# S5 layer's end: input products before the state products, three Toeplitz matrices copied by ScalarE, four state sums on TensorE

## The chip, the core and the metric

The kernel runs on one NeuronCore of a Trainium2 chip. Five engines work in parallel, each through its own instruction stream in order: TensorE (PE, matrix products), VectorE (DVE), ScalarE (ACT), GpSimd (POOL) and SyncE (SP, which here only issues DMA transfers). They wait for each other through semaphores. SBUF is the on-chip memory of 128 partitions; PSUM has eight banks (`ps[:, 0..7, :]`, 512 fp32 columns each) into which TensorE accumulates. The metric is the device time of one execution in microseconds (us), lower is better, given as the median of the runs. A profiled execution gives a trace; its times count from the start of the span.

## The reference

The program computes two blocks of two layers each, on 512 tokens of width 1024, in fp32. The change touches only the first layer of the first block, the S5 state-space mixer, and the first product after it. Cut to that:

```python
def s5_mixer(u, lam_re, lam_im, log_dt, b_re, b_im, c_re, c_im, d, w_glu):
    dt = exp(log_dt); a = exp((lam_re + i lam_im) * dt)     # per group (64) and state (64)
    bb = coef(a, lam) * (b_re + i b_im)
    # per group g of 16 channels, over the 512 tokens:
    #   x[t] = a * x[t-1] + bb @ u[t];   y[t] = Re(c @ x[t])
    y = y + d * u
    y = gelu(y)
    ab = y @ w_glu
    return ab[..., :dm] * sigmoid(ab[..., dm:])

# first_block, layer 0
h = h + s5_mixer(rmsnorm(h), ...)
h = h + square(relu(rmsnorm(h) @ w_up)) @ w_down
h = h + sigmoid(rmsnorm(h) @ w_ple_gate) * (p[0] @ w_ple_proj)   # "proj0" is p[0] @ w_ple_proj
```

Everything else (attention, three more layers, 288 strips of weights in all) follows after it and is not touched.

## The kernel before

**Tiling of the S5 layer.** The 512 tokens are cut into 64 chunks (`NC`) of `ST` = 8 tokens. The 64 groups of 16 channels are worked in `NSL` = 8 slices of `SG` = 8 groups. A partition of the input `u` is (token in chunk, channel in group) = 8 x 16 = 128; its free axes are group and chunk. The output of a group is the sum of two products. The *input product* is `u[:, g, :]` times `T`, the group's block-Toeplitz matrix (128 x 128) of the kernel inside a chunk. The *state product* is `S[:, g, :]` (the state entering the chunk) times an output matrix made of powers of a and of c.

**Making the state.** For each slice DVE builds the input matrix `E` (`inputs(sl)`), PE transposes it (L955), ACT copies it to `ET` (L593), PE multiplies it by `u` into bank `SX` = 5 (L970), and ACT copies the result to `vsb` (`sums(sl)`, L578). SP swaps the two halves of partitions of `vsb` by two DMAs into `vsw` (L387). DVE rotates it (`scan(sl)`, L1490 to L1495: the second multiply L1492 waits for the swap), a second swap of `z2` into `zsw` follows, and `turn_back(sl)` (L1501 to L1504) writes `S` and increments `s_ready`. PE also makes the in-chunk kernel: L977, 8 products with 16 columns a slice, into banks 0 and 1; after slices 3 and 7 ACT copies a half of it to `kst` (`kernel_part`, L597), DVE adds the diagonal (`kernel_diagonal`, L1551, `kst_ready`).

**Making T.** `T` holds two halves of 32 groups, `T[:, half, lag * 16 + channel, group]`, so that the group is the innermost axis: a group's matrix is read with a step of 32 floats. A half is written by 8 DMAs, one for each lag (`toeplitz`, L340, of 32 to 256 KB). Half 0 is issued by ACT in three portions during slices 5, 6 and 7; half 1 by SP after the input `p` of proj0, when `s_ready` has reached 8.

**The end of the layer.** Groups are taken in 4 pairs of slices. DVE makes the output matrices of slice sl in `outputs(sl)`: two multiplies (L329, L330) and, for pair 3 only, an add (L334). For pairs 0 to 2 (`SUMS` = 3) the add is left out and PE does a second state product with the second matrix. Slices 0 and 1 are made between the last two scans, 2 to 7 behind the last `turn_back`. PE's order is written out:

```python
outputs_of(0); outputs_of(1); features_of(0)
outputs_of(2); features_of(1)
outputs_of(3); features_of(2)
short_strip("proj0", 0, ...)      # 8 x 3 products of 512 columns
features_of(3)
```

`outputs_of(pair)` is 16 input products (L996) and 32 (pair 3: 16) state products (L1004); each fp32 matmul is two instructions in the trace. The outputs lie in banks 0 to 3, pairs 2 and 3 reusing the banks of 0 and 1 after the gelu. `features_of(pair)` is 8 transposes (L1015) of the gelu's output into banks 6 and 7. ACT does the gelu (L634, two a pair), then the fp32r high part of the features (`feature_highs`, L640), DVE the low part (`feature_lows`, L1635). Behind that the program is a stream of *strips* of weights: SP loads `raw`, ACT rounds it to `whi` (`split_strip`, L523), POOL makes `wlo` (`low_strip`, L488, 4 pieces, from the moment when all output matrices are made, `g_ready` 8), and PE does three 512-column products for each tile (L928, L929, L930). proj0 has two strips (`Ph`, `Pl`), the glu 16 (`Bh`, `Bl`).

Of the kernel before, what the change touches and what calls it, by code (L numbers as in the profile page):

```python
# [69 lines left out]
for _name, _n in [("p0", 2), ("y", 8), ("mlp0", 8), ("hid0_0", 8), ("hid0_1", 8), ("hid0_2", 8), ("hid0_3", 8), ("gate0", 8),  # L70
                  ("kvq", 16), ("o", 8), ("p1", 2), ("mlp1", 8), ("hid1_0", 8), ("hid1_1", 8), ("hid1_2", 8), ("hid1_3", 8),
                  ("gate1", 8), ("even", 8), ("conv", 8), ("ret", 8), ("odd", 8), ("lat", 5), ("oo", 8)]:
    XT[_name] = _x
    _x += _n
# [49 lines left out]
def program(nc, a):  # L124

    with ExitStack() as top:
# [152 lines left out]
        k_out = sem("k_out")  # L279
        kst_ready, t_zero, g_ready, y_ps, yg_ready, yt_ps = (sem(n) for n in ("kst_ready", "t_zero", "g_ready", "y_ps", "yg_ready", "yt_ps"))  # L280
# [18 lines left out]
        SUMS = 3  # L299
# [41 lines left out]

        def out_place(sl):

            return (G if sl // 2 % 2 == 0 else E)[:, sl % 2, :, :]
# [5 lines left out]
        features = ps[:, SY:SZ + 1, :].rearrange("p b (t s c) -> p s c (b t)", t=ST // 2, s=2)  # L350
# [21 lines left out]
        def _(sp):  # L372
# [16 lines left out]
            for sl in range(NSL):  # L389
# [7 lines left out]
                change_over(zsw, z2, zp)  # L397

            sp.wait_ge(s_ready, NSL)
            sp.dma_start(p_raw[:, :, :], a["p"][0, :, :, :]).then_inc(in_p, 16)  # L400
            toeplitz(sp, 1, range(ST))
# [70 lines left out]
        def _(pool):  # L472
# [20 lines left out]
            for r in range(RING):  # L493
                low_strip(0, r)
# [14 lines left out]
        def _(act):  # L509
# [70 lines left out]
            def rotations(q):  # L580
# [4 lines left out]
                ch.link(nc.scalar.activation(Wc[:, gs, :], Wc[:, gs, :], ACT.Abs))  # L585
                if q == 0:
                    sums(0)
                nc.scalar.activation(Wc[:, gs, :], Wc[:, gs, :], ACT.Sin, bias=C("halfpi"), scale=-2 * PI_IN).then_inc(w_ready, 1)
# [10 lines left out]
            TOEP = {NSL // 2 + 1: range(3), NSL // 2 + 2: range(3, 6), NSL - 1: range(6, ST)}  # L599
# [6 lines left out]
            for sl in range(NSL):  # L606
# [17 lines left out]
                if sl == NSL - 2:  # L624
                    act.wait_ge(s_ready, 2)
                    split_strip(0, 0)

            def gelu(half):
# [5 lines left out]
                nc.scalar.activation(yt[:, pair % 2, :, 4 * b:4 * b + 4, :], ps[:, half % 4, :].rearrange("p (g t h) -> p t g h", g=4, t=ST),  # L634
                                     ACT.Gelu_apprx_tanh).then_inc(yg_ready, 1)

            def feature_highs(pair):

                act.wait_ge(yt_ps, pair + 1)
                nc.scalar.activation(X["B"][0][:, 2 * pair:2 * pair + 2, :].rearrange("p m (c t) -> p m c t", t=ST), features, ACT.Copy).then_inc(x_hi, 2)  # L640
                xs[0] += 2

            act.wait_ge(s_ready, NSL)
            gelu(0)
            gelu(1)
# [275 lines left out]
        def _(pe):  # L921
# [10 lines left out]
            def short_strip(name, l, per, k_tiles, x, xt, x0=0, banks=None):  # L932
# [3 lines left out]
                for q in range(per):  # L936
# [4 lines left out]
                    for k in range(k_tiles):  # L941
                        pe.wait_ge(x_lo, xt + x0 + k + 1)
# [6 lines left out]
            def transpose_inputs(sl):  # L949
                pe.wait_ge(e_ready, sl + 1)  # L950
                for half in range(2):
# [4 lines left out]
                    last.then_inc(et_ps, 1)  # L956

# [6 lines left out]
            for sl in range(NSL):  # L964
# [10 lines left out]
                for g in range(SG):  # L975
                    gg = sl * SG + g
                    last = nc.tensor.matmul(ps[:, gg // 32, gg % 32 * GH:(gg % 32 + 1) * GH], E[:, sl % 2, g, :], bC[:, 0, gg * GH:(gg + 1) * GH],  # L977
                                            start=True, stop=True)
                last.then_inc(e_used, 1)
            def out_half(pair, g, b):  # L980

                half = 2 * pair + g // 4
                return ps[64 * b:64 * b + 64, half % 4, g % 4 * P:(g % 4 + 1) * P]

            def outputs_of(pair):

                pe.wait_ge(toep[pair // 2], 16 * ST)
                if pair == 0:
                    pe.wait_ge(k_out, 2)
                for g in range(SG):  # L990
                    half = 2 * pair + g // 4
                    if g % 4 == 0 and half >= 4:
                        pe.wait_ge(yg_ready, half - 3)
# [1189 lines left out]
```

## Time and profile before

| | us |
|---|---|
| median of 3 runs | 1926.41 (1925.15 to 1927.17) |
| the profiled execution | 1925.83 |
| its span in the trace | 1923.9 |
| PE busy in the span | 1858.0 (97%) |
| stretch of the S5 layer up to PE's first product of the glu | 0 to 158.73 |

The profile page gives the busy time of each engine and the chain that ended last. PE is busy nearly all the time behind the S5 layer. In the S5 layer the engines take turns, and DVE is the busiest. The granted clock of TensorE (PEclk, share of its full 2.4 GHz) is 0.50 from 30 us to 120 us and 1.00 afterwards.

### The profile page before, as it was taken

The page shows a single profiled execution, that of the slowest core. Times are in us where ns is not written, and L with a number is a line of the kernel's source. Part 1 is how long each engine was busy: PE and PEld are TensorE (multiplying, and loading weights), DVE is VectorE, ACT ScalarE, POOL GpSimd, SP SyncE. Part 2 cuts the span into 40 slices and gives each one's busy share as a digit, 9 for nine tenths or more (in the row PEclk, how much of TensorE's full clock was granted, in tenths as well). Part 3 has the DMA queues.
Part 4 walks back from the last instruction along what each step waited for, and adds up shares of the span by engine and source line. Part 5 has one row for each costly group of instructions (what it writes and reads, how often), then busy time and mean ns, then how long its engine had stood idle before and what let it go on. Part 6 is the DMA issues. An engine that isn't in the chain of part 4 may idle for free.

```text
span 1923.9 us, 25055 instructions
## 1 busy us (share of the span) xinstructions
PE 1858.0 (97%) x8878; PEld 1518.7 (79%) x8878; DVE 880.5 (46%) x1297; ACT 748.4 (39%) x1172; POOL 873.9 (45%) x1176
## 2 busy tenths in 40 slices
PE   4799999999999999999999999999999999899997
PEld 3788888888888777888888888788888878687776
DVE  8994232121225699532121226751355551466653
ACT  5534343232324468533232324423333342333662
POOL 1006555555545611655554555665454445262222
PEclk7579999999999999999999999999999999899999
DMA  4135333333332321233333333352222223141111
GB/s 161 44 88 163 94 99 93 104 93 93 98 99 88 118 61 38 88 99 98 99 98 89 104 91 89 93 164 88 88 79 83 80 87 90 59 121 55 34 55 44
DMA packets 51426, 173.56 MB, mean 90 GB/s; under 512 B 6688, under 2 KB 7072, under 8 KB 50704
## 3 DMA queue, kind: packets, MB, share of 16 engines
q1 hardware_dynamic: 49920, 169.55, 29.6%
q10 hardware_dynamic: 1424, 2.88, 0.5%
q8 instruction: 55, 0.90, 0.2%
q14 instruction: 27, 0.22, 0.0%
HBM read 161.21 MB, written 2.10 MB: 85 GB/s over the span
## 4 chain that ended last, share of the span: by engine, by line
PE 36%; issue 29%; POOL 27%; DVE 6%; ACT 1%; DMA 1%; POOLq 0%; SPq 0%; ACTq 0%; DVEq 0%
POOL wlo L488 27%; PE ps L928 10%; PE ps L930 9%; PE ps L929 9%; PE ps L1367 1%; PE ps L1358 1%; PE ps L1357 1%; PE ps L1120 1%; DVE E L329 1%; DVE E L334 1%; DMA swap<-vsb 1%; PE ps L1087 0%; DVE bt L330 0%; PE ps L1068 0%; PE ps L1292 0%
## 5 line engine op out<-in xcount | busy, mean ns | idle before, releaser
L488 POOL TENSOR_TENSOR wlo<-raw,whi 128x256 fp32r<-128x256 f32 x1152 | 861.1, 780 | 1001.5 <-ACT whi L523 888.8
L523 ACT ACTIVATE whi<-raw 128x1024 fp32r<-128x1024 f32 x288 | 302.0, 1052 | 375.1 <-PE ps L930 368.4
L928 PE MATMUL ps<-Ch,whi 128*128 128x512 f32 x912 | 361.7, 397 | 0.9 <-POOL wlo L488 0.9
L930 PE MATMUL ps<-Ch,wlo 128*128 128x512 f32 x912 | 355.4, 390 | 0.0
L929 PE MATMUL ps<-Cl,whi 128*128 128x512 f32 x912 | 355.0, 389 | 0.0
L928 PE MATMUL ps<-Ah,whi 128*128 128x512 f32 x656 | 265.1, 404 | 5.8 <-DVE Al L1594 4.1
L930 PE MATMUL ps<-Ah,wlo 128*128 128x512 f32 x656 | 256.2, 391 | 0.0
L929 PE MATMUL ps<-Al,whi 128*128 128x512 f32 x656 | 256.0, 390 | 0.0
L928 PE MATMUL ps<-Bh,whi 128*128 128x512 f32 x640 | 250.2, 391 | 0.0
L930 PE MATMUL ps<-Bh,wlo 128*128 128x512 f32 x640 | 249.0, 389 | 0.0
L929 PE MATMUL ps<-Bl,whi 128*128 128x512 f32 x640 | 249.0, 389 | 0.0
L928 PEld LDWEIGHTS ps<-Ch,whi 128*128 128x128 f32 x912 | 171.2, 188 | 41.8 <-issue 4.2
L930 PEld LDWEIGHTS ps<-Ch,wlo 128*128 128x128 f32 x912 | 171.2, 188 | 36.3
L929 PEld LDWEIGHTS ps<-Cl,whi 128*128 128x128 f32 x912 | 171.3, 188 | 35.2 <-issue 1.2
L928 PEld LDWEIGHTS ps<-Ah,whi 128*128 128x128 f32 x656 | 123.6, 188 | 35.0 <-issue 8.4
L929 PEld LDWEIGHTS ps<-Al,whi 128*128 128x128 f32 x656 | 123.8, 189 | 27.0 <-issue 2.9
L930 PEld LDWEIGHTS ps<-Ah,wlo 128*128 128x128 f32 x656 | 123.5, 188 | 26.1
L928 PEld LDWEIGHTS ps<-Bh,whi 128*128 128x128 f32 x640 | 120.1, 188 | 25.7 <-issue 0.7
L929 PEld LDWEIGHTS ps<-Bl,whi 128*128 128x128 f32 x640 | 120.1, 188 | 25.6 <-issue 0.7
L930 PEld LDWEIGHTS ps<-Bh,wlo 128*128 128x128 f32 x640 | 120.1, 188 | 24.9
L1698 DVE TENSOR_TENSOR h<-ps,h 128x512 f32 x48 | 33.2, 692 | 216.4 <-PE ps L930 216.4
L689 ACT ACTIVATE sg<-ev 128x512 f32<-128x512 f32 x64 | 40.5, 632 | 212.2 <-DVE ev L1689 212.2
(363 smaller groups left out, 2078.4 us busy)
## 6 DMA issues: line engine op xcount, KB each, us to landing
raw<-in_w SPq DMA_DIRECT2D x288, 512.0 KB, 3.6
u<-in_xch SPq DMA_DIRECT2D x1, 2048.0 KB, 8.2
swap<-vsb SPq DMA_DIRECT2D x16, 128.0 KB, 2.3
swap<-zz SPq DMA_DIRECT2D x16, 128.0 KB, 2.3
h<-in_xfm SPq DMA_DIRECT2D x2, 1024.0 KB, 7.4
out<-h SPq DMA_DIRECT2D x8, 256.0 KB, 2.1
bB<-in_bc SPq DMA_DIRECT2D x1, 1024.0 KB, 10.2
bC<-in_bc SPq DMA_DIRECT2D x1, 1024.0 KB, 12.8
```

The source lines that it names most:

```text
L329: eng.tensor_tensor(cols4(out), pws(pw), mat(x), ALU.mult)
L334: return eng.tensor_tensor(out, out, tr, op)
L488: last = nc.gpsimd.tensor_tensor(wlo[:, r, cc], raw[:, r, cc], whi[:, r, cc].bitcast(F32), ALU.subtract)
L523: nc.scalar.activation(whi[:, slot, :], raw[:, slot, :], ACT.Copy).then_inc(hi_ready, 1)
L689: nc.scalar.activation(sg[:, :], ev[:, 0, :], ACT.Square)
L928: nc.tensor.matmul(out, whi[:, slot, w], xh, start=first, stop=False)
L929: nc.tensor.matmul(out, whi[:, slot, w], xl, start=False, stop=False)
L930: return nc.tensor.matmul(out, wlo[:, slot, w], xh, start=False, stop=last)
L1120: last = nc.tensor.transpose(ps[:, bank, k * P:(k + 1) * P], src[:, k * P:(k + 1) * P], C("ident"))
L1357: nc.tensor.matmul(ps[:, un % 2, 0:keys], qn[:, hh, qs], kn[:, hh, 0:keys], start=True, stop=False)
L1358: nc.tensor.matmul(ps[:, un % 2, 0:keys], qr[:, hh // 2, qs], krz[:, hh % 2, 0:keys], start=False, stop=True).then_inc(sc_ps, 1)
L1698: V.tensor_tensor(h[:, o, :], bank(name, j), h[:, o, :], ALU.add).then_inc(evac, 1)
```

## The change

What it does, part by part:

- **Banks.** Half `h` of the outputs goes to bank `h` (0 to 7), not `h % 4`; the features of a pair go to that pair's own two banks. PE no longer waits for a gelu before input products.
- **PE's order.** `outputs_of` is cut into `input_products` and `state_products`; the order is inputs 1, inputs 0, states 0, inputs 2, inputs 3, states 1, features 0, states 2, features 1, states 3, features 2, proj0's first strip, features 3.
- **Copies of T.** ACT copies the Toeplitz matrices of pairs 1, 2 and 3 into contiguous places (`flatten(pair)`, a copy of 128 x 2048 elements each; places: `bB` for pairs 1 and 2, the second half of `Wsn` for 3). It reads runs of 16 groups and writes with a step of 128 floats. Pair 0 is still read from `T`. The copy of pair 1 stands on ACT between the strip 0 split and `sums(7)` and waits for half 0 of T; that of pair 2 waits for PE's input products 1 and half 1 of T; that of pair 3 comes behind it, and the first gelu behind that.
- **Sums.** `SUMS` = 4: pair 3 too has its sum on PE; DVE's two adds are gone and 16 more state products are there.
- **Last sums sooner.** Four of the eight kernel products of slice 6 are moved behind the last `u` x `ET` products (slice 7).
- **Toeplitz DMAs.** Lags 6 and 7 of half 0 are issued by SP after slice 5's swap, not by ACT in slice 7. Half 1 is issued by SP ahead of the load of `p`, and `kernel_diagonal(1)` stands ahead of `turn_back(7)`.
- **Slice 0.** `sums(0)` stands ahead of ACT's Abs; `scaled_inputs(1)` ahead of `scan(0)`.
- **proj0.** Its own semaphores `p_hi`, `p_lo`; the splits of strips 1 and 2 come behind `feature_highs(0)`; POOL's low parts of strips 2 and 3 wait for `y_ps` 7, that of strip 1 for `p_lo`.

```diff
-        SUMS = 3
+        SUMS = 4
+        spent = bB[:, :, :].rearrange("p b (g n) -> p (b g) n", n=P)
+        flat = (None, spent, spent, Wsn[:, GR // 2:GR, :].rearrange("p (g a) c -> p g (a c)", a=P // NC))
...
                 change_over(zsw, z2, zp)
-
+                if sl == NSL // 2 + 1:
+                    toeplitz(sp, 0, range(6, ST))
+
+            toeplitz(sp, 1, range(ST))
             sp.wait_ge(s_ready, NSL)
             sp.dma_start(p_raw[:, :, :], a["p"][0, :, :, :]).then_inc(in_p, 16)
-            toeplitz(sp, 1, range(ST))
...
             pool.wait_ge(g_ready, NSL)
-            for r in range(RING):
+            low_strip(0, 0)
+            pool.wait_ge(p_lo, 2)
+            low_strip(0, 1)
+            pool.wait_ge(y_ps, 7)
+            for r in range(2, RING):
                 low_strip(0, r)
...
+            def flatten(pair):
+
+                act.wait_ge(toep[pair // 2], 16 * ST)
+                gs = slice(pair % 2 * 2 * SG, (pair % 2 + 1) * 2 * SG)
+                nc.scalar.copy(flat[pair].rearrange("p g n -> p n g"), T[:, pair // 2, :, gs]).then_inc(t_flat, 1)
+
-            TOEP = {NSL // 2 + 1: range(3), NSL // 2 + 2: range(3, 6), NSL - 1: range(6, ST)}
+            TOEP = {NSL // 2 + 1: range(3), NSL // 2 + 2: range(3, 6)}
...
                     split_strip(0, 0)
+                    act.wait_ge(e_ready, NSL)
+                    flatten(1)
...
+            act.wait_ge(t_used, 1)
+            flatten(2)
             act.wait_ge(s_ready, NSL)
+            flatten(3)
             gelu(0)
             gelu(1)
...
+                if sl == NSL - 1:
+                    kernel_products(sl - 1, SG // 2, SG)
+                kernel_products(sl, 0, SG // 2 if sl == NSL - 2 else SG)
...
+            def input_products(pair):
 
                 pe.wait_ge(toep[pair // 2], 16 * ST)
                 if pair == 0:
                     pe.wait_ge(k_out, 2)
+                else:
+                    pe.wait_ge(t_flat, pair)
+                if pair == 2:
+                    pe.wait_ge(v_sb, NSL)
...
-            outputs_of(0)
-            outputs_of(1)
+            input_products(1)
+            input_products(0)
+            state_products(0)
+            input_products(2)
+            input_products(3)
+            state_products(1)
             features_of(0)
-            outputs_of(2)
+            state_products(2)
             features_of(1)
-            outputs_of(3)
+            state_products(3)
             features_of(2)
...
+            scaled_inputs(1)
             for sl in range(NSL):
                 scan(sl)
-                if sl == 0:
-                    scaled_inputs(1)
...
                     outputs(sl + 2 - NSL)
-                turn_back(sl)
                 if sl == NSL - 1:
                     kernel_diagonal(1)
+                turn_back(sl)
```

How the instructions stand on ACT from the last DMAs of lags 3 to 5 on (the number is the row's place in the stream). `T<-kst` are the Toeplitz DMAs, `vsb<-ps` is `sums(7)`, `kst<-ps` is `kernel_part(1)`, `zz<-ps` the gelu. Before:

```order
60 L523 ACTIVATE whi<-raw 128x1024 [waits raw_in0,s_ready]
61 L578 COPY vsb<-ps 128x512 [waits z_ready,v_ps]
62 L609 COPY zz<-tab 128x8x63
63 L340 DMA T<-kst 112x512 [waits t_zero,kst_ready]
64 L340 DMA T<-kst 128x512
65 L597 COPY kst<-ps 128x32x16 [waits e_used]
66 L634 ACT_TABLE_LOAD [waits y_ps]
67 L634 ACTIVATE zz<-ps 128x8x64 [waits s_ready]
```

After:

```order
60 L537 ACTIVATE whi<-raw 128x1024 [waits raw_in0,s_ready]
61 L617 COPY bB<-T 128x128x16 [waits toep0,e_ready]
62 L592 COPY vsb<-ps 128x512 [waits z_ready,v_ps]
63 L629 COPY zz<-tab 128x8x63
64 L611 COPY kst<-ps 128x32x16 [waits e_used]
65 L617 COPY bB<-T 128x128x16 [waits toep1,t_used]
66 L617 COPY Wsn<-T 128x128x16 [waits toep1,s_ready]
67 L656 ACT_TABLE_LOAD
68 L656 ACTIVATE zz<-ps 128x8x64 [waits y_ps] x2
```

The two Toeplitz DMAs have left ACT, and three copies out of T have come: one ahead of `sums(7)`, two ahead of the first gelu.

On SP, from the swap of `zz` in slice 5 on. Before:

```order
22 L387 DMA swap<-zz 64x512 x2
23 L387 DMA swap<-vsb 64x512 x2
24 L387 DMA swap<-zz 64x512 x2
25 L387 DMA swap<-vsb 64x512 x2
26 L387 DMA swap<-zz 64x512 x2
27 L400 DMA swap<-in_p 128x1024
28 L340 DMA T<-kst 16x512
```

After:

```order
22 L395 DMA swap<-zz 64x512 x2
23 L342 DMA T<-kst 112x512
24 L342 DMA T<-kst 128x512
25 L395 DMA swap<-vsb 64x512 x2
26 L395 DMA swap<-zz 64x512 x2
27 L395 DMA swap<-vsb 64x512 x2
28 L395 DMA swap<-zz 64x512 x2
29 L342 DMA T<-kst 16x512
```

Lags 6 and 7 of half 0 stand ahead of slice 6's swap, and half 1 of T follows directly on the last swap, with the load of `p` behind it.

On PE, from the last transposes on. Before:

```order
22 L955 MATMUL ps<-cst,E 128x128 x8
23 L977 MATMUL ps<-bC,E 128x16 x8
24 L970 MATMUL ps<-u,ET 128x64 x8
25 L977 MATMUL ps<-bC,E 128x16 x8
26 L996 MATMUL ps<-T,u 64x128 x16
27 L1004 MATMUL ps<-G,S 64x128 x3
```

After:

```order
22 L980 MATMUL ps<-cst,E 128x128 x8
23 L986 MATMUL ps<-bC,E 128x16 x4
24 L1003 MATMUL ps<-u,ET 128x64 x8
25 L986 MATMUL ps<-bC,E 128x16 x12
26 L1028 MATMUL ps<-bB,u 64x128 x16
27 L1028 MATMUL ps<-T,u 64x128 x16
28 L1041 MATMUL ps<-G,S 64x128 x3
```

Four kernel products have moved behind the last `u` x `ET` products, and the input products of pair 1, from the copy in `bB`, stand ahead of those of pair 0.

## Rows read from the trace of the kernel before

**Rows 1.** The page: busy time of each engine, share of the span.

```profile
PE 1858.0 (97%) x8878; PEld 1518.7 (79%) x8878; DVE 880.5 (46%) x1297; ACT 748.4 (39%) x1172; POOL 873.9 (45%) x1176
```

**Rows 2.** Timeline of slice 0: start, duration, engine, line, operation [idle before].

```profile
33.59 0.58 ACT L578 COPY vsb<-ps 128x512 f32<-128x512 f32 x1
34.20 1.19 SPq L387 DMA_DIRECT2D swap<-vsb  x2
37.12 0.69 DVE L1492 TENSOR_TENSOR zz<-Wsn,swap 128x512 f32<-128x512 f32 x1 [0.84 <-DMA swap<-vsb]
39.71 0.67 DVE L1532 TENSOR_TENSOR u<-u,ssum 128x512 f32<-128x512 f32 x1
```

**Rows 3.** Timeline of DVE, from the last scan on.

```profile
115.39 0.69 DVE L1492 TENSOR_TENSOR zz<-Wsn,swap 128x512 f32<-128x512 f32 x1 [2.71 <-DMA swap<-vsb]
...
120.24 0.69 DVE L1501 TENSOR_TENSOR zz<-Wc,zz 128x512 f32<-128x512 f32 x1
...
122.41 0.68 DVE L1551 TENSOR_TENSOR kst<-kst,d 16x512 f32<-16x512 f32 x1
```

**Rows 4.** Timeline of PE, 106 us to the glu's first product.

```profile
106.57 3.65 PE L970 MATMUL ps<-u,ET 128*128 128x64 f32 x16
110.02 3.54 PE L977 MATMUL ps<-bC,E 128*128 128x16 f32 x16
115.65 3.74 PE L996 MATMUL ps<-T,u 128*64 128x128 f32 x32 [2.09 <-DMA T<-kst]
...
132.48 3.69 PE L996 MATMUL ps<-T,u 128*64 128x128 f32 x32
...
139.60 1.09 PE L1015 MATMUL ps<-cst,zz 128*128 128x128 f32 x8
140.62 3.69 PE L996 MATMUL ps<-T,u 128*64 128x128 f32 x32
144.13 1.94 PE L1004 MATMUL ps<-E,S 128*64 128x128 f32 x32
...
146.84 0.48 PE L928 MATMUL ps<-Ph,whi 128*128 128x512 f32 x1
...
158.73 0.39 PE L928 MATMUL ps<-Bh,whi 128*128 128x512 f32 x1
```

**Rows 5.** Timeline of ACT and of the two issuing queues (ACTq, SPq).

```profile
103.60 1.84 ACTq L340 DMA_DIRECT2D T<-kst  x3
105.54 1.06 ACT L523 ACTIVATE whi<-raw 128x1024 fp32r<-128x1024 f32 x1 [1.42 <-issue]
110.26 0.58 ACT L578 COPY vsb<-ps 128x512 f32<-128x512 f32 x1 [3.66 <-PE ps L970]
...
110.87 1.10 SPq L387 DMA_DIRECT2D swap<-vsb  x2
...
123.12 6.00 SPq L340 DMA_DIRECT2D T<-kst  x8
```

**Rows 6.** DMA issues: KB each, median us from issue to landing.

```profile
T<-kst SPq DMA_DIRECT2D x1, 256.0 KB, 2.8
T<-kst ACTq DMA_DIRECT2D x1, 192.0 KB, 2.8
```

**Rows 7.** Groups of ACT by shape: count, busy us, mean ns, idle before.

```profile
L593 ACT COPY ET<-ps 128x512 f32<-128x512 f32 x16 | 9.2, 584 | 16.8 <-PE ps L955 16.8
L597 ACT COPY kst<-ps 128x512 f32<-128x512 f32 x2 | 2.1, 1031 | 2.2 <-PE ps L977 2.2
L523 ACT ACTIVATE whi<-raw 128x1024 fp32r<-128x1024 f32 x288 | 302.0, 1052 | 375.1 <-PE ps L930 368.4 <-DMA raw<-in_w 5.2 <-issue 1.4
```

**Rows 8.** Stretches: length, busy PE, PEld, DVE, ACT, POOL, PEclk, DMA share, GB/s.

```profile
23.80:28.40 4.60, 1.09 (x8) 0.85 (x8) 4.53 (x6) 1.48 (x4) 2.07 (x5) 1.00 0.00 0
28.40:29.40 1.00, 0.00 (x0) 0.00 (x0) 0.97 (x3) 1.00 (x1) 1.00 (x3) 0.54 0.00 0
...
120.30:121.30 1.00, 0.92 (x14) 0.93 (x16) 0.95 (x3) 0.00 (x0) 0.00 (x0) 0.83 0.15 35
```

More of the change, by code:

```diff
@@ L639, in feature_highs @@
                 act.wait_ge(yt_ps, pair + 1)
-                nc.scalar.activation(X["B"][0][:, 2 * pair:2 * pair + 2, :].rearrange("p m (c t) -> p m c t", t=ST), features, ACT.Copy).then_inc(x_hi, 2)
+                nc.scalar.activation(X["B"][0][:, 2 * pair:2 * pair + 2, :].rearrange("p m (c t) -> p m c t", t=ST), features(pair), ACT.Copy).then_inc(x_hi, 2)
                 xs[0] += 2
+            act.wait_ge(t_used, 1)
+            flatten(2)
             act.wait_ge(s_ready, NSL)
+            flatten(3)
             gelu(0)
@@ L647, in _ @@
             for k in range(2):
-                high("P", k, p_raw[:, k, :])
-            for t in range(1, LEAD):
-                split_strip(t, 0)
+                nc.scalar.activation(X["P"][0][:, k, :], p_raw[:, k, :], ACT.Copy).then_inc(p_hi, 1)
             gelu(2)
@@ L653, in _ @@
             feature_highs(0)
+            for t in range(1, LEAD):
+                split_strip(t, 0)
             gelu(4)
@@ L956, in transpose_inputs, with kernel_products @@
                     last.then_inc(et_ps, 1)
+            def kernel_products(sl, first, end):
+                for g in range(first, end):
+                    gg = sl * SG + g
+                    last = nc.tensor.matmul(ps[:, gg // 32, gg % 32 * GH:(gg % 32 + 1) * GH], E[:, sl % 2, g, :], bC[:, 0, gg * GH:(gg + 1) * GH],
+                                            start=True, stop=True)
+                if end == SG:
+                    last.then_inc(e_used, 1)
             pe.wait_ge(sq_x, 1)
@@ L974, in _ @@
                 pe.wait_ge(c_ready, 1)
[L975 to L979, printed above, removed]
+                if sl == NSL - 1:
+                    kernel_products(sl - 1, SG // 2, SG)
+                kernel_products(sl, 0, SG // 2 if sl == NSL - 2 else SG)
             def out_half(pair, g, b):
-                half = 2 * pair + g // 4
-                return ps[64 * b:64 * b + 64, half % 4, g % 4 * P:(g % 4 + 1) * P]
-            def outputs_of(pair):
+                return ps[64 * b:64 * b + 64, 2 * pair + g // 4, g % 4 * P:(g % 4 + 1) * P]
+            def input_products(pair):
                 pe.wait_ge(toep[pair // 2], 16 * ST)
@@ L989, in outputs_of, with state_products @@
                     pe.wait_ge(k_out, 2)
+                else:
+                    pe.wait_ge(t_flat, pair)
+                if pair == 2:
+                    pe.wait_ge(v_sb, NSL)
                 for g in range(SG):
-                    half = 2 * pair + g // 4
-                    if g % 4 == 0 and half >= 4:
-                        pe.wait_ge(yg_ready, half - 3)
                     for b in range(2):
                         gg = (2 * pair + b) * SG + g
-                        nc.tensor.matmul(out_half(pair, g, b), u[:, gg, :], T[:, gg // (GR // 2), :, gg % (GR // 2)], start=(g % 4 == 0), stop=False)
+                        lags = flat[pair][:, gg % (2 * SG), :] if pair else T[:, 0, :, gg]
+                        last = nc.tensor.matmul(out_half(pair, g, b), u[:, gg, :], lags, start=(g % 4 == 0), stop=False)
+                if pair == 1:
+                    last.then_inc(t_used, 1)
+            def state_products(pair):
                 pe.wait_ge(g_ready, 2 * pair + 2)
@@ L1121, in transposes @@
                 return last
-            short_strip("proj0", 1, 4, 2, "P", XT["p0"])
+            short_strip("proj0", 1, 4, 2, "P", 0, low=p_lo)
             strips("glu", "B", XT["y"], n=16)
@@ L1649, in _ @@
                 out_ready("proj0", m)
-                V.tensor_copy(ple[:, m, :], ps[:, (0, 1, NRM, SX)[m], :]).then_inc(evac, 1)
+                V.tensor_copy(ple[:, m, :], bank("proj0", m)).then_inc(evac, 1)
             feature_lows(3)
```

38 lines of the change are left out of this document (19 added, 19 removed).

## Prediction

> **What bounds the kernel now.** I read the page first: PE is busy 97% of the span [rows 1], and behind the S5 layer it runs without a pause. So the change can move the time only by moving the moment at which that unbroken stretch begins. Its first fixed points are proj0's first product at 146.84 us and the glu's first at 158.73 [rows 4]. Nothing behind them is touched, so a shift of proj0's start is a shift of the end, one for one, as long as POOL and the loads keep up.
>
> Next I read the timelines of the layer's end. DVE reaches the last scan's second multiply at 115.39 after idling 2.71 us for the swap of `vsb` [rows 3]; that swap hangs on `sums(7)`, ACT's copy at 110.26, which hangs on PE's `u` x `ET` products, 106.57 plus 3.65 [rows 4, 5]. `turn_back(7)` then ends and `kst` is ready at 122.41 + 0.68 = 123.09, half 1 of T is issued from 123.12 [rows 3, 5], and PE works without a gap from about 120.4 to the glu. In that stretch a pair costs 3.51 us of input products (140.62 to 144.13) read with a step of 32 floats, and 7.12 - 3.51 = 3.61 us of state products in 64 instructions (132.48 to 139.60, less the 3.51); transposes take 140.62 - 139.60 = 1.02 [rows 4]. With one place the state products are 32 instructions in 1.94 [rows 4], contiguous. So a contiguous T should bring 32 input instructions to about 1.86, a gain of 1.65 for each pair.
>
> **The ideal sum.** Input products 1 leave the dense stretch for PE's idle time ahead of it (-3.5); those of pairs 2 and 3 lose 1.65 each (-3.3); pair 3's second place adds 1.75. That is -5.05 us on PE, if PE waits for nothing. The rest of the sum asks what the copies do to that. I work on the clock of the trace of before and subtract the early gain at the end.
>
> **Early gain.** In slice 0 DVE idles 0.84 for the swap, 3.53 us behind the start of `sums(0)` at 33.59; the scaling of `u` (0.67) stood behind the scan and now fills that hole, and the copy comes a little sooner [rows 2]. DVE is nearly unbroken from there, so 0.6 to 0.9 passes on; I take 0.8.
>
> **The price of a copy.** No row shows `flatten`. It moves 2048 elements a partition, reads runs of 16 floats and writes with a step of 128 floats. From below: contiguous copies take 584 ns for 512 elements and 1052 for 1024, so 0.91 ns an element and 0.12 fixed, 2.0 us for 2048. From above and nearest in kind: `kst`, the same engine and operation with a write step of 32 floats, takes 1031 ns for 512, that is 1.78 ns an element, 3.75 us for 2048 [rows 7]. I take 3.75, since the write is strided; the step is four times longer here, so 5.5 us stays the upper end.
>
> [...]
>
> **First copy, a new wait on ACT.** It waits for all of half 0. The third of the DMAs issued from 103.60 starts near 104.83 and lands 2.8 later, 107.6 [rows 5, 6]. SP's lags 6 and 7 are issued from about 99 and have landed by then; their data end as the swap of slice 6 begins, 0 to 0.5 us on DVE, taken as 0. So the copy runs 107.6 to 111.35. Queued behind it on ACT is `sums(7)`. PE has its products ready sooner: half of the 3.54 us of kernel products [rows 4] is moved behind, so 106.57 - 1.75 + 3.65 = 108.5 instead of 110.2. But ACT is free only at 111.35. "Last sums sooner" turns into 1.1 us later.
>
> Then the swap. Before it took 5.13 us from `sums(7)` to DVE (110.26 to 115.39), with two Toeplitz DMAs beside it; undisturbed it took 3.53 in slice 0 [rows 2, 3, 5]. Those DMAs are gone from there: 111.35 + 3.53 = 114.9, 0.5 sooner than before. From the multiply to the end of `outputs(1)` it is 120.24 - 115.39 = 4.85 [rows 3], so 119.75; `kernel_diagonal(1)` 0.65, so `kst` is ready at 120.4, 2.7 sooner than before.
>
> **Half 1 of T.** Before, the 8 issues took 6.00 us and the last landed at 123.12 + 5.4 + 2.8 = 131.3, behind the load of `p` [rows 5, 6]. Without that load ahead of them the last could start after 4.2 us, 7.0 in all; I take 7.4, so it lands at 127.8.
>
> **Second and third copy.** PE: kernel products end at 113.6, input products 1 at half clock take 3.6 (32 instructions at twice 56 ns), pair 0 strided 3.7, which ends at 120.9; states 0 until 124.5. Now PE is out of work: input products 2 need the copy of pair 2, which cannot start before 127.8. It ends at 131.55, the third at 135.3. PE idles 124.5 to 131.55, does pair 2 inside the third copy, and goes on at 135.3. From there its own chain binds: 1.86 + 3 x 3.61 + 3 x 1.02 = 15.75, and proj0 starts at 151.05. Before it was 146.84: +4.2; less the early gain, +3.4.
>
> **What else is queued there.** The first gelu stands behind the third copy, but features 0 come 5.5 us behind it on PE, and table load, two gelus and the two highs of `p` take 3.7. `outputs(6)` on DVE waits for states 1 (140.8), two slices without adds take 4.8, done at 145.5, against need at 146.4: hidden by 0.9. The two adds removed (1.25 each) therefore give nothing, but without their removal this cover would be gone. POOL starts `wlo` when `g_ready` is 8 and is some 2 us ahead of proj0; `p`, its lows and the bank change are at nothing for the same reason. I bound these covers at 0 to 1 us.
>
> **TensorE's clock.** It is granted 1.00 from about 120.5, some 5 us after the Toeplitz products begin at 115.65. It fell once, at about 28.9, after 4.6 us in which PE had 8 transposes, 1.09 us busy [rows 4, 8]. Here PE does nothing for 7 us, so I expect 1.2 GHz again. Pair 2 at that clock takes 3.6, still inside the third copy; pair 3's begin 3.7 us after work resumes and run slow for about a microsecond. Price 0 to 5.4 (pair 3's inputs and all of states 1 at half speed, 1.86 + 3.6); I take 0.6.
>
> [...]
>
> **Sum.** +4.2 - 0.8 + 0.6 = +4.0 us. The profiled execution took 1925.83 (span 1923.9 and 1.9 around it), 0.6 below the median of the runs; on the median 1926.41 + 4.0 = **1930.4**.
>
> **Rivals.**
>
> *The copies run at the contiguous rate* (not slower). Then the first ends at 109.6, the last scan's multiply comes at 113.1, `kst` at 118.6, half 1 lands at 126.0, the copies end at 130.0, proj0 starts at 145.75: -1.1 - 0.8 = -1.9, 1924.5. Each microsecond of a copy counts three times in this chain, so the sign turns at a copy of about 2.6 us. For it: only the writes are strided, and an activation of 1024 takes 1052. Against: `kst`.
>
> *The copies are dearer than `kst`*, 5.5 us for the longer step: 3 x 1.75 = +5.3 on top, 1935.7.
>
> *The clock stays low through states 1*: up to +4.8 on top, 1935.2. For it: the break of 7 us and a second, short one before pair 3. Against: work that is as dense as what raised it before.
>
> *The ideal*: T's half 1 and both copies are there when PE is. -5.05 - 0.8, about 1920.5. Against: the last scan, the eight issues and two copies stand in one line that ends behind 124.5 at any price above.
>
> **How the numbers follow.** A measurement of this kernel can tell about 0.2%, 3.9 us, from no change. The forecast lies just at that bound. Chances: forecast 0.52 (own range 1928 to 1932.5, just over half of it beyond 3.9), contiguous rate 0.22, dearer copies 0.10, clock 0.10, ideal 0.06. Slower by over 0.2%: 0.27 + 0.10 + 0.10 = 0.47. Within: 0.25 and 0.18 of the contiguous rate, 0.43. Faster: 0.06 and the rest, 0.10. The range leaves out the ideal below and most of the dearer copies above: 1923.5 to 1935.5.
>
> **What would show it.** Copies out of T of 3.6 to 3.9 us; `sums(7)` starting on the end of the first copy; PE idle for about 7 us for ACT ahead of input products 2, with a granted clock of 0.50 behind it; input products 2 and 3 with 32 instructions in 1.9 us at full clock; proj0's first product near 150 to 151. It is wrong if the copies take 2 us, if half 1 lands before 125, or if the input products read no faster from the copies.

## The result and the profile after

| | before | changed |
|---|---|---|
| median, us | 1926.20 (1924.38 to 1927.57, 20 runs) | 1929.32 (1928.13 to 1931.81, 20 runs) |
| ratio to before | | 1.0019, 95% interval 1.0013 to 1.0025 |
| the profiled execution (its span) | 1925.83 (1923.9) | 1931.73 (1929.6) |
| first product of proj0 in the trace | 146.84 | 151.40 |
| first product of the glu | 158.73 | 163.29 |

The change costs 3.1 us. That is slower than before beyond the interval, and just inside the 0.2% that the prediction named as its line between "slower" and "the same". The forecast was 1930.4, in a range of 1923.5 to 1935.5. The layer's end came 4.56 us later in this trace. The other 1.3 us by which the two profiled executions differ arise near 692 us; a section below comes to that.

ACT's timeline of the changed kernel from the last DMAs of lags 3 to 5 on (L617 is `flatten`, L592 `sums`, L611 `kernel_part`, L656 the gelu), which answers to [rows 5]:

```profile
101.85 1.82 ACTq L342 DMA_DIRECT2D T<-kst  x3
103.77 1.06 ACT L537 ACTIVATE whi<-raw 128x1024 fp32r<-128x1024 f32 x1 [1.40 <-issue]
105.91 3.78 ACT L617 COPY bB<-T 128x2048 f32<-128x2048 f32 x1 [1.08 <-DMA T<-kst]
109.50 0.62 ACT L592 COPY vsb<-ps 128x512 f32<-128x512 f32 x1
...
127.32 3.76 ACT L617 COPY bB<-T 128x2048 f32<-128x2048 f32 x1 [14.45 <-DMA T<-kst]
130.85 3.77 ACT L617 COPY Wsn<-T 128x2048 f32<-128x2048 f32 x1
134.64 1.28 ACT L656 ACT_TABLE_LOAD   x1
```

A copy takes 3.77 us. The first starts when half 0 of T has landed, and `sums(7)` starts on its end: no idle time stands before it. The second starts on the landing of half 1, after 14.45 us of idle time, and the third directly behind. The issuing queue of SP in the same stretch:

```profile
110.14 2.15 SPq L395 DMA_DIRECT2D swap<-vsb  x2
...
119.59 5.01 SPq L342 DMA_DIRECT2D T<-kst  x8
```

DVE's timeline (L1531 is the scan's second multiply, L1590 the diagonal), answering to [rows 3]:

```profile
110.23 0.69 DVE L1529 TENSOR_TENSOR zz<-Wc,vsb 128x512 f32<-128x512 f32 x1
114.05 0.69 DVE L1531 TENSOR_TENSOR zz<-Wsn,swap 128x512 f32<-128x512 f32 x1 [3.13 <-DMA swap<-vsb]
...
118.89 0.67 DVE L1590 TENSOR_TENSOR kst<-kst,d 16x512 f32<-16x512 f32 x1
...
141.39 1.23 DVE L331 TENSOR_TENSOR E<-pwr,bC 128x1024 f32<-128x1024 f32 x1 [10.32 <-PE ps L1041]
```

DVE comes to the last scan 1.8 us earlier than before and then waits 3.13 us for the swap, longer than the 2.71 of before. Later it idles 10.32 us for states 1: the adds that were taken from it had been no burden.

PE's timeline, answering to [rows 4] (L1028 the input products, L1050 the feature transposes, L953 proj0 and glu):

```profile
106.56 5.25 PE L986 MATMUL ps<-bC,E 128*128 128x16 f32 x24
111.73 3.68 PE L1028 MATMUL ps<-bB,u 128*64 128x128 f32 x32
115.20 3.68 PE L1028 MATMUL ps<-T,u 128*64 128x128 f32 x32
...
131.17 3.68 PE L1028 MATMUL ps<-bB,u 128*64 128x128 f32 x32 [8.43 <-issue]
134.76 3.03 PE L1028 MATMUL ps<-Wsn,u 128*64 128x128 f32 x32
...
141.22 1.09 PE L1050 MATMUL ps<-cst,zz 128*128 128x128 f32 x8
145.88 1.09 PE L1050 MATMUL ps<-cst,zz 128*128 128x128 f32 x8
150.55 1.09 PE L1050 MATMUL ps<-cst,zz 128*128 128x128 f32 x8
151.40 0.48 PE L953 MATMUL ps<-Ph,whi 128*128 128x512 f32 x1
```

PE stands idle for 8.43 us, which the view calls "issue", but it starts again at 131.17, at the end of the second copy (127.32 + 3.76 = 131.08). The contiguous input products of pairs 1 and 2 take 3.68 us, no less than the strided ones of before: they run at half clock (pair 1 for the most part before the clock first rises at 116.5). The stretches (busy PE, PEld, DVE, ACT, POOL, PEclk, DMA share, GB/s) show it, answering to [rows 8]:

```profile
122.40:127.00 4.60, 0.34 (x8) 0.10 (x2) 4.53 (x5) 0.00 (x0) 0.00 (x0) 0.97 0.85 236
127.00:131.00 4.00, 0.00 (x0) 0.00 (x0) 3.96 (x4) 3.68 (x2) 0.00 (x0) 0.50 0.31 113
131.00:137.00 6.00, 5.83 (x54) 5.58 (x56) 0.07 (x1) 5.97 (x6) 0.00 (x0) 0.50 0.01 3
137.00:141.00 4.00, 4.00 (x77) 4.00 (x74) 0.00 (x0) 1.65 (x4) 0.00 (x0) 1.00 0.02 4
```

After some 4 us without work the granted clock is 0.50, and it stays there for the first 5.8 us of work.

### The profile page after: what moved, and what is told of

It reads as the page before. It is cut to its first block, busy times and chain, and to the rows that moved or that the text cites. A ratio compares the mean times of both kernels' runs of the same rounds, so it can differ in the third digit from the quotient of the medians.

```text
span 1929.6 us, 25122 instructions
## 1 busy us (share of the span) xinstructions
PE 1859.1 (96%) x8910; PEld 1521.8 (79%) x8910; DVE 878.8 (46%) x1295; ACT 759.2 (39%) x1175; POOL 878.3 (46%) x1176
## 4 chain that ended last, share of the span: by engine, by line
PE 35%; issue 31%; POOL 27%; DVE 6%; ACT 1%; POOLq 0%; DMA 0%; ACTq 0%; DVEq 0%
POOL wlo L498 27%; PE ps L953 10%; PE ps L955 9%; PE ps L954 9%; PE ps L1406 1%; PE ps L1397 1%; PE ps L1396 1%; PE ps L1159 1%; PE ps L1126 0%; DVE E L336 0%; DVE bt L332 0%; DVE E L331 0%; PE ps L1107 0%; PE ps L1331 0%; PE ps L1334 0%
## 5 line engine op out<-in xcount | busy, mean ns | idle before, releaser
L953 PE MATMUL ps<-Ch,whi 128*128 128x512 f32 x912 | 362.0, 397 | 0.6 <-POOL wlo L498 0.6
L953 PE MATMUL ps<-Ah,whi 128*128 128x512 f32 x656 | 265.1, 404 | 6.0 <-DVE Al L1632 4.3
L953 PE MATMUL ps<-Bh,whi 128*128 128x512 f32 x640 | 250.2, 391 | 0.0
L953 PEld LDWEIGHTS ps<-Ch,whi 128*128 128x128 f32 x912 | 171.5, 188 | 41.4 <-issue 4.2
L953 PEld LDWEIGHTS ps<-Ah,whi 128*128 128x128 f32 x656 | 123.8, 189 | 35.0 <-issue 8.3
L953 PEld LDWEIGHTS ps<-Bh,whi 128*128 128x128 f32 x640 | 120.1, 188 | 25.4 <-issue 0.7
## 6 DMA issues: line engine op xcount, KB each, us to landing
u<-in_xch SPq DMA_DIRECT2D x1, 2048.0 KB, 10.2
```

Of the source, the lines that this page charges most:

```text
L953: nc.tensor.matmul(out, whi[:, slot, w], xh, start=first, stop=False)
```

## The experiments

The theory: one line of copies and DMAs sets the layer's end. It runs from half 0 of T over the first copy, `sums(7)`, the swap, the last scan, `outputs(1)`, `kst`, half 1 of T, the second and third copy to PE's own chain. The rival: the loss is PE's own, in its clock, its added state products and input products that gain nothing, and the copies lie beside the path. "proj0" below is the start of its first product in the trace. The ratios are to the kernel before, and an interval that holds 1 means no clear difference. Runs 1 to 5 are edits of the changed kernel and run 6 of the kernel before; the diffs of runs 7 to 10 are each against the run named in the heading.

**1. Without the first copy.** PE reads pair 1 from T.

```diff
                     act.wait_ge(e_ready, NSL)
-                    flatten(1)
...
-                        lags = flat[pair][:, gg % (2 * SG), :] if pair else T[:, 0, :, gg]
+                        lags = flat[pair][:, gg % (2 * SG), :] if pair > 1 else T[:, gg // (GR // 2), :, gg % (GR // 2)]
```

> The changed kernel without its first copy alone: PE reads pair 1 from T with the step of 32 floats. Theory (one line of copies: first copy, sums(7), swap, last scan, kst, half 1 of T, second and third copy, PE's chain): sums(7) starts when PE's products are ready, near 106.8 instead of 109.5 us, and everything behind moves by the same 2.7: half 1 of T has landed near 124.6, PE idles near 5.8 instead of 8.4 us, proj0's first product near 148.7 instead of 151.4, the time about 2.7 us below the changed kernel. Rival (the loss is PE's own: its clock, the added state products, input products that gain nothing): the first copy is beside the path, proj0 starts at 151.4 as before the removal.

Measured: proj0 at 148.64, median 1928.43, ratio 1.0007 (0.9998 to 1.0016). `sums(7)` started at 106.69, the second copy at 124.75, PE idled 6.23 us. Every point in the S5 layer stands where the theory put it, to 0.4 us. "Last sums sooner" had been undone by the copy ahead of them.

```profile
106.69 0.59 ACT L592 COPY vsb<-ps 128x512 f32<-128x512 f32 x1 [1.97 <-PE ps L1001]
...
124.75 3.74 ACT L617 COPY bB<-T 128x2048 f32<-128x2048 f32 x1 [11.95 <-DMA T<-kst]
```

The total fell less than proj0 did, 0.9 us by the medians against 2.76. The section on the clock takes that up.

**2. Without the second and third copy.**

```diff
-            act.wait_ge(t_used, 1)
-            flatten(2)
             act.wait_ge(s_ready, NSL)
-            flatten(3)
```

> The changed kernel without its second and third copy: PE reads pairs 2 and 3 from T. Theory: sums(7) stays at 109.5 and half 1 lands at 127.3; PE starts input products 2 there, two times 3.5 us, and reaches states 1 at 134.4 instead of 137.6; proj0 near 148.1, about 3.3 us less than the changed kernel. Rival (the copies are beside the path and pay in faster reading): input products are 3.3 us dearer together and proj0 starts at about 154.

Measured: proj0 at 148.80, 2.60 sooner than changed; median 1927.91, ratio 1.0012 (1.0003 to 1.0021). The theory said 3.3. It is less because half 1 reached PE at 127.96, 0.6 later than it reached ACT in the changed kernel. SP's eight issues took 5.97 us here, against 5.01 there, from a start 0.3 sooner:

```profile
119.29 5.97 SPq L342 DMA_DIRECT2D T<-kst  x8
...
127.96 7.23 PE L1025 MATMUL ps<-T,u 128*64 128x128 f32 x64 [5.53 <-DMA T<-kst]
```

PE reached states 1 7.05 us behind that point, against 6.44 behind the start of input products 2 in the changed kernel. So the two copies saved PE 0.6 us and made it wait longer than that; the rival's 154 is out.

**3. Without any copy.**

```diff
-                    flatten(1)
...
-            flatten(2)
...
-            flatten(3)
```

> The changed kernel without any copy, all else kept. Theory: both effects add, 2.7 + 3.3: half 1 lands near 124.6, states 1 start near 131.6, proj0 near 145.4, 1.4 us ahead of the kernel before (146.84), time about 1.5 us below before and 4.5 to 6 below the changed kernel. Rival: if the removed waits only make room for others, the two gains do not add and proj0 stays above 147.

Measured: proj0 at 146.64, median 1925.80, ratio 0.9999 (0.9990 to 1.0008). The gain on the changed kernel is 4.76 where the two alone gave 2.76 + 2.60 = 5.36, and where 6.0 was expected. The miss is in the last DMA, read from the list of issues (KB each, us to landing) of this run:

```profile
T<-kst SPq DMA_DIRECT2D x1, 256.0 KB, 4.4
T<-kst SPq DMA_DIRECT2D x1, 224.0 KB, 3.1
```

and of the run without the first copy:

```profile
T<-kst SPq DMA_DIRECT2D x1, 256.0 KB, 3.3
T<-kst SPq DMA_DIRECT2D x1, 224.0 KB, 3.4
```

From the first issue to the landing of the last it was 7.7 to 7.8 us in three runs (changed, 1 and 4), 8.7 and 8.9 in runs 2 and 3. In run 2 that is the longer issue (5.97 us), and the last lag landed 3.2 us behind its own, as in the changed kernel. In run 3 the issues took 5.02, as there, and the last lag alone was 1.1 us slower. The 512 KB load of `p` follows 5.0 to 6.0 us behind the first issue in all of them; what lengthened the issue in one run and the landing in the other is open.

Without its copies the change equals the kernel before, within 0.25 us in the trace and in the time. So the copies account for the whole of the loss, and the other parts of the change come to nothing in sum. That the early gain (1.84, run 6) pays for PE's added state products (1.75) would fit, but no run separates the two.

**4. Contiguous copies.** As many elements between the same places, the waits kept. This kernel leaves out the reordering, so PE multiplies by matrices in a wrong order; it serves only to time the copy.

```diff
-                nc.scalar.copy(flat[pair].rearrange("p g n -> p n g"), T[:, pair // 2, :, gs]).then_inc(t_flat, 1)
+                nc.scalar.copy(flat[pair], T[:, pair // 2, 64 * (pair % 2):64 * (pair % 2) + 64, :].rearrange("p (g a) c -> p g (a c)", a=4)).then_inc(t_flat, 1)
```

> The three copies move as many elements of T between the same places, but read and write them contiguously, so the matrices of pairs 1 to 3 are wrong in order; all waits are kept. It measures what the stride costs. Theory (the write step doubles a copy): a copy takes 2.0 instead of 3.77 us, the first frees sums(7) at 107.8 (1.7 sooner), the other two end 3.5 sooner after that, the clock falls for less; proj0 near 146.2, 5.2 less than in the changed kernel and about even with the kernel before. Rival (the copies are slow for another reason, as both ends in SBUF or their length): they still take 3 us or more and proj0 stays above 149.

Measured: 1.90 us for a copy, proj0 at 147.53, median 1926.84, ratio 1.0002 (0.9993 to 1.0011).

```profile
105.87 1.90 ACT L617 COPY bB<-T 128x2048 f32<-128x2048 f32 x1 [1.09 <-DMA T<-kst]
107.68 0.58 ACT L592 COPY vsb<-ps 128x512 f32<-128x512 f32 x1
```

The step doubles the copy, and 1.87 us of copy are worth 3.87 us at proj0. The prediction's factor was three; the first copy gave 1.8, the other two 3.6, together 5.4. PE took 1.6 of that back: its input products 2 ran at half clock for 3.4 us, and a third copy of 1.89 us no longer hides them.

```profile
127.51 3.68 PE L1028 MATMUL ps<-bB,u 128*64 128x128 f32 x32 [5.18 <-issue]
130.94 2.98 PE L1028 MATMUL ps<-Wsn,u 128*64 128x128 f32 x32
```

**5. The step on the read side.** The same matrices, read with a step, written contiguously.

```diff
-                nc.scalar.copy(flat[pair].rearrange("p g n -> p n g"), T[:, pair // 2, :, gs]).then_inc(t_flat, 1)
+                nc.scalar.copy(flat[pair], T[:, pair // 2, :, gs].rearrange("p n g -> p g n")).then_inc(t_flat, 1)
```

> The three copies make the same contiguous matrices, but in the other order of elements: they read T with a step of 32 floats and write contiguously. If a step costs the same on the read side as on the write side, a copy takes 3.7 to 3.8 us again and proj0 starts at 151.4. If only the writes cost, it takes 2.0 us and proj0 starts near 147.5, as with the wholly contiguous copies.

Measured: 3.70 to 3.78 us a copy, one run of 1928.66, proj0 at 150.57. A step of 32 floats on the read side costs as much as one of 128 on the write side. Other orders were not tried.

```profile
105.85 3.78 ACT L617 COPY bB<-T 128x2048 f32<-128x2048 f32 x1 [1.07 <-DMA T<-kst]
```

The Trainium skill states in "SBUF — State Buffer", section "Door 1: The DMA port swizzle (why `[64,N]` ≈ `[32,N]`)", that SBUF has lines of 16 bytes and that each access that crosses to a new one pays. The traces agree that a step costs, for ScalarE, reading or writing (3.78 against 1.90 us), and for TensorE reading T at full clock (3.69 against 1.93 us, run 10). No run here varied the step, so the 16 bytes themselves are not shown. That proj0 came 0.83 us sooner than in the changed kernel is the clock: it rose at about 135 here and at 137 there.

**6. The two edits in slice 0 alone, on the kernel before.**

```diff
                 nc.scalar.activation(Wsn[:, gs, :], Wc[:, gs, :], ACT.Sin, scale=C("turn"))
-                ch.link(nc.scalar.activation(Wc[:, gs, :], Wc[:, gs, :], ACT.Abs))
                 if q == 0:
                     sums(0)
+                ch.link(nc.scalar.activation(Wc[:, gs, :], Wc[:, gs, :], ACT.Abs))
...
+            scaled_inputs(1)
             for sl in range(NSL):
                 scan(sl)
-                if sl == 0:
-                    scaled_inputs(1)
```

> The kernel before with the two edits in slice 0 alone (sums(0) ahead of Abs, the scaling of u ahead of the first scan). Theory: DVE's idle 0.84 us in slice 0 goes and carries through to the end, since DVE is unbroken from there: 0.9 us less at every later point, proj0 at 145.9, time 0.9 below before; if the idle 0.8 in slice 4 goes too, as it did in the changed kernel, 1.7 and 145.1. Rival (the layer's end is set by PE's dense stretch, not by DVE): proj0 at 146.84, no gain.

Measured: proj0 at 145.00, 1.84 sooner than before; median 1924.14 against 1925.76, ratio 0.9993 (0.9984 to 1.0002), no clear difference by the interval, though the medians differ by about the size of the shift. Both waits for a swap, that of slice 0 (0.84) and one of 0.80 in slice 4, are gone from DVE's timeline. Why the second went is not shown; it is gone in the changed kernel too.

**7. Run 3 (no copies) with states 1 and features 0 ahead of input products 2 and 3.**

```diff
             state_products(0)
-            input_products(2)
-            input_products(3)
             state_products(1)
             features_of(0)
+            input_products(2)
+            input_products(3)
```

> The changed kernel without copies, and with PE's order turned: states 1 and features 0 ahead of input products 2 and 3, which the eight banks allow. Theory (PE waits for half 1 of T with nothing else in its queue): states 1 start when DVE has made outputs 3, near 123.7, PE idles 1.3 instead of 3.5 us, the clock does not fall, proj0 starts near 144.5, 2.1 ahead of the run without copies; time about 2.3 below before. Rival (half 1 lands late enough that PE only waits elsewhere): proj0 stays at 146.6.

Measured: proj0 at 144.56, median 1924.05 against 1925.76, ratio 0.9988 (0.9979 to 0.9997). PE no longer waits for half 1, and the clock did not fall. The order of the changed kernel had put the work that waits for the latest data ahead of work that was ready.

**8. Run 7 with pair 3 summed on DVE again.**

```diff
-        SUMS = 4
+        SUMS = 3
```

> As states_first_4, but pair 3 is summed by two adds on DVE again (SUMS = 3). Theory: PE is the bound there and DVE idle, so PE's 1.75 us of second state products go from the path and the adds (2.5 us) are hidden before states 3: proj0 near 142.8, time about 4 below before. Rival (DVE, which needs states 1 to be done before it may begin outputs 6, becomes the bound): outputs 7 end near 134.6 if they start at 127.3, well ahead of the need near 140; if they are late by more than that, proj0 stays at 144.5 or more.

Measured: proj0 at 143.81, median 1922.14, ratio 0.9981 (0.9972 to 0.9990). PE's state products 3 are 1.97 us instead of 3.6, but proj0 moved only 0.75: the last swap came 0.5 later in this run, and from the last transposes to proj0 it took 0.5 longer, with a new wait for the lows of `p`.

```profile
140.55 1.97 PE L1034 MATMUL ps<-E,S 128*64 128x128 f32 x32
...
143.81 0.47 PE L948 MATMUL ps<-Ph,whi 128*128 128x512 f32 x1 [0.27 <-DVE Pl L1676]
```

**9. Run 8 with one copy put back, that of pair 2,** behind the first two gelus, where ACT is idle and PE is not, and the lows of `p` ahead of the second feature lows.

```diff
             gelu(0)
             gelu(1)
+            flatten(2)
...
+            act.wait_ge(t_used, 1)
             feature_highs(0)
```

> states_first_3 with one copy put back, that of pair 2, on ACT behind the first two gelus, and the low parts of p ahead of the second feature lows. Theory (a copy pays where ACT is idle and PE has other work): half 1 has landed near 125.5, the copy ends near 129.2, when PE has just finished features 0, so input products 2 take 1.9 instead of 3.5 us and all behind moves by 1.6; the wait of 0.27 for the lows of p goes. proj0 near 142.0 instead of 143.8, time about 1.5 below states_first_3. Rival (the copy ends late, or delays the gelus 2 and 3 and the highs): proj0 at 143.8 or later.

Measured: proj0 at 142.55, median 1920.83 against 1925.98, ratio 0.9972 (0.9962 to 0.9982). The gain of 1.26 is 0.55 short of the 1.8 expected, and two edits share it. The features of pair 2, behind both input products and states 2, moved by only 0.75, since PE waited 0.90 us for the copy's end; the other 0.51 arose behind the last transposes, where the earlier lows of `p` took the wait of run 8 away.

```profile
125.94 3.86 ACT L617 COPY bB<-T 128x2048 f32<-128x2048 f32 x1 [2.77 <-DMA T<-kst]
...
129.90 1.97 PE L1024 MATMUL ps<-bB,u 128*64 128x128 f32 x32 [0.90 <-issue]
```

**10. Run 9 with the copy of pair 3 in its place.**

```diff
             gelu(1)
-            flatten(2)
+            flatten(3)
...
-            act.wait_ge(t_used, 1)
             feature_highs(0)
```

> As one_copy, but the copy put back is that of pair 3, and pair 2 is read from T. Theory: in one_copy PE waited 0.9 us for the end of the copy (3.86 us from the landing at 125.94); input products 2 from T now fill that time (128.9 to 132.4) and those of pair 3 find their copy ready: proj0 near 141.7 instead of 142.55, time 0.8 below one_copy. Rival (something else ends last there, as the low parts of p or the outputs of DVE): proj0 stays at 142.5.

Measured: proj0 at 141.19, 1.36 sooner still, of which the edit made 0.7: states 1 had already started 0.65 sooner than in run 9 (123.61 for 124.26), because the last swap came 0.66 sooner. The median is 1921.55 against 1925.12, ratio 0.9979 (0.9970 to 0.9988). By the interval it is not better than run 9, although its S5 layer is the shortest of all.

```profile
128.28 3.69 PE L1024 MATMUL ps<-T,u 128*64 128x128 f32 x32
131.79 1.93 PE L1024 MATMUL ps<-Wsn,u 128*64 128x128 f32 x32
```

**11. The changed kernel once more.**

> The changed kernel once more, for a second profile. Its proj0 started 4.56 us late in the first profile, its median is only 3.1 us above before, and its runs lie in two groups, near 1929.1 and 1931.4. Theory (the shift in the S5 layer is fixed by engines and copies, and the groups come from TensorE's clock at later short pauses): proj0 again between 150.5 and 151.5, and the total differs from the first profile's by whether the clock falls near 692 us. Rival: the S5 layer itself takes two lengths, and in the faster group proj0 starts near 149.

Measured: proj0 at 151.18, median 1929.92, ratio 1.0021 (1.0012 to 1.0030). The S5 layer took the same length, and the clock fell again near 694 us. This profile too was of the upper group of runs (1931.58), so the lower one was not seen.

**Where the rest of the time is.** The time of each profiled execution less the start of its proj0 is the time of everything that no edit touched. It falls into two groups, by whether the granted clock drops for a few microseconds at a short pause of PE in the attention, between 682 and 698 us:

| run | proj0 | profiled us | rest | clock drops there |
|---|---|---|---|---|
| before | 146.84 | 1925.83 | 1779.0 | no |
| no_last_copies | 148.80 | 1927.34 | 1778.5 | no |
| no_copies | 146.64 | 1924.96 | 1778.3 | no |
| read_strided | 150.57 | 1928.66 | 1778.1 | no |
| early_edits | 145.00 | 1923.76 | 1778.8 | no |
| states_first_3 | 143.81 | 1921.66 | 1777.9 | no |
| one_copy | 142.55 | 1920.93 | 1778.4 | no |
| changed | 151.40 | 1931.73 | 1780.3 | yes |
| changed_again | 151.18 | 1931.58 | 1780.4 | yes |
| no_first_copy | 148.64 | 1928.59 | 1780.0 | yes |
| contiguous_copies | 147.53 | 1927.88 | 1780.4 | yes |
| states_first_4 | 144.56 | 1924.91 | 1780.4 | yes |
| copy_pair3 | 141.19 | 1921.13 | 1779.9 | yes |

Stretches of the changed kernel:

```profile
690.00:692.00 2.00, 0.87 (x9) 0.76 (x8) 1.97 (x2) 0.32 (x1) 1.60 (x3) 1.00 0.00 0
692.00:694.00 2.00, 0.73 (x6) 0.36 (x3) 1.93 (x7) 1.33 (x5) 1.18 (x2) 0.84 0.00 0
694.00:696.00 2.00, 2.00 (x10) 1.90 (x9) 1.97 (x2) 2.00 (x9) 0.00 (x0) 0.50 0.71 219
```

and of the run without the last copies, where the same pause leaves the clock alone:

```profile
690.00:692.00 2.00, 0.90 (x9) 0.90 (x9) 1.96 (x6) 1.87 (x7) 0.64 (x1) 1.00 0.22 31
692.00:694.00 2.00, 2.00 (x12) 1.43 (x12) 1.93 (x4) 1.96 (x7) 0.00 (x0) 1.00 0.64 231
694.00:696.00 2.00, 2.00 (x14) 1.28 (x10) 1.97 (x6) 1.56 (x5) 0.00 (x0) 1.00 0.04 8
```

The rest is 1777.9 to 1779.0 without the drop and 1779.9 to 1780.4 with it, some 1.8 us apart.

Not all of that is the drop. ACT rounds the 288 strips (`split_strip`) in the same order in every kernel, so their starts show where two traces drift apart. Two strips in the kernel before:

```profile
591.47 1.05 ACT L523 ACTIVATE whi<-raw 128x1024 fp32r<-128x1024 f32 x1
...
790.52 1.04 ACT L523 ACTIVATE whi<-raw 128x1024 fp32r<-128x1024 f32 x1
```

and in the changed kernel:

```profile
596.02 1.04 ACT L537 ACTIVATE whi<-raw 128x1024 fp32r<-128x1024 f32 x1
...
796.47 1.05 ACT L537 ACTIVATE whi<-raw 128x1024 fp32r<-128x1024 f32 x1
```

Up to 600 us every trace lies from that of before by its shift of proj0 (here 4.56), so the S5 layer's shift is passed on one for one. Across the attention the distance grows by 1.3 to 1.55 us in the six traces with the drop (here 1.4) and changes by less than 0.1 in the six others. The remaining tenths come later. All 13 traces, that of the kernel before too, have one more low stretch from about 1650 us on, and in read_strided and states_first_3, the two lowest rests, it is shorter (6.8 for 10.2 us), and the distance falls there by some 1.4 and 1.2.

The changed kernel's own runs lie in two groups, near 1929.1 and 1931.4. The drop's 1.4 us is more than half of their distance, but neither profile caught the lower group. All this is a connection over 13 profiles, not an experiment: no run held everything else fixed and moved the pause.

## Why the prediction was right, point by point

Times on the left are those of the prediction, less the 0.8 us of early gain that it subtracts at the end, so that they can be held against the trace.

| step | predicted | measured |
|---|---|---|
| early gain at the last scan | 0.8 | 1.76 |
| a copy | 3.75 | 3.77 |
| first copy starts | 106.8 | 105.91 |
| `sums(7)` | 110.55 | 109.50 |
| from there to the scan's second multiply | 3.53 | 4.55 |
| `kst` ready | 119.6 | 119.56 |
| half 1 landed | 127.0 | 127.32 |
| PE idle | 7.05 | 8.43 |
| third copy ends | 134.5 | 134.62 |
| clock | +0.6 | +1.0 |
| proj0 | 150.85 | 151.40 |

- **A new wait on ACT: right**, and shown by run 1.
- **The price of a copy: right.** The `kst` row carried over, and a step four times longer cost no more. The bound from the contiguous rows, 2.0, is met by the contiguous copy (1.90, run 4). That each microsecond of a copy counts three times was too much: 1.87 us of copy were worth 3.87 us, a factor of two, since PE becomes the limit at the third copy.
- **Early gain: mis-sized**, 1.76 for 0.8. The prediction counted one stall of DVE; the stall of 0.80 in slice 4 went as well, as run 6 shows with 1.84.
- **The swap: mis-sized the other way**, and the term that was furthest off. The 3.53 us of slice 0 was taken as the undisturbed price. It consists of 0.61 from the start of the sums to SP's issue, 1.19 for the two issues, and 1.73 from there to DVE's multiply. In slice 7 it was 4.55: 0.64, 2.15 and 1.76. So nearly all of the 1.02 lies in SP's issue of the two DMAs (`110.14 2.15` above). That issue took 1.93 to 2.15 us in the five profiles that keep the first copy and 1.10 or 1.11 in the eight others; why is open. Runs 1 and 3 need 4.7 with an issue of 1.10. There the swap of `zz` was issued less than 1 us ahead and the DMA engines were 75% busy between 107 and 108 us; that this was the reason is not tested. With 4.55 to 4.7 where no Toeplitz DMA runs beside it, those DMAs had cost the swap 0.4 to 0.6 us of its 5.13, not 1.6, and moving them away gave almost nothing.
- **Luck in the sum.** These two errors, 0.96 and 1.02, cancel almost exactly: `kst` came within 0.1 us of the forecast for two wrong reasons.
- **PE's idle time: 8.43 for 7.05**, because PE finished states 0 at 122.7 instead of 123.7: its kernel products and inputs 1 and 0 took the whole early gain, while half 1 of T did not.
- **The clock: right in kind.** It fell in the pause (near 126.7; in the kernel before it had fallen at 28.5, not 28.9). The loss is 6.46 us from 134.76 to the features at 141.22, against 1.86 + 3.61 at full clock: 1.0.
- **A sign that was badly chosen.** The prediction calls itself wrong if the input products read no faster from the copies. In the changed kernel pairs 1 and 2 took 3.68 us, as from `T`, and pair 3, partly at full clock, 3.03; the 1.9 us it named for both late pairs did not appear. The reading itself was right: 1.97 and 1.93 at full clock in runs 9 and 10. The sum had priced pair 2 at half clock, so the time did not suffer.
- **The covers held.** No gelu, DVE output, POOL strip or low part appears as a wait of PE. The removed adds gave nothing, as DVE's idle 10.32 us shows.
- **The total: 3.1 instead of 4.0.** The S5 layer lost 4.56, more than the 4.0; the median lost less. The rest behind proj0 varies by 2 us, 1.3 to 1.55 of it with the clock in the attention, which the prediction did not know. That the median came within 1.1 us of the forecast owes something to this variation and to the two errors that cancel. The profiled executions, at 5.9, overstate the change for the same reason.

## What to carry to other kernels

Making an operand contiguous by a copy pays only where the copying engine is idle and the consumer has other work: the copy of pair 1 cost 2.8 us ahead of `sums(7)`, and one as large (pair 2), put behind two gelus with ready work ahead of its consumer, took part in a version 5 us faster than the kernel before. Put ready products ahead of those that wait for the latest DMA before making any of them cheaper, and look at what is queued behind an inserted instruction on its own engine.
When a local gain of 1 to 2 us does not appear in the total, compare the untouched rest of the two traces, with its granted clock, before doubting the gain.

## What the runs showed of the hardware

A copy by ScalarE took 1.8 ns an element with a read step of 32 floats or a write step of 128 (3.70 to 3.78 us), and 0.93 contiguous (1.90 us). TensorE read T with a step of 32 floats in 3.7 us at either clock, and the contiguous copy in 3.68 at 1.2 GHz and 1.93 at 2.4 GHz: contiguity is worth nothing to it at the low clock. In the S5 layer, pauses of PE from 3.5 us (no_copies) to 8.6 us (read_strided) brought the low clock each time (in no_copies 0.7 us after PE had resumed), and those of 1.2 to 1.8 us (runs 7 to 10) did not. It then lasted for 3.4 us (no_copies) to 5.8 us (changed) of work, and after pauses of 8.6 and 8.4 us, with the same products behind them, for 3.9 (read_strided) and 5.8 (changed). SP's issue of two DMAs took 1.1 us or 1.9 to 2.15, that of eight 5.0 or 6.0, and the last of the eight landed 3.2 or 4.4 us behind its issue, in kernels that differ little; the cause is open.
